# ScalarE scales the last doubling of the rotation tables, one softplus step moves ahead of a weight split, and the convolution statistics run one weight unit later

**Profiler page.** One profiled execution on the slowest core, in us unless ns is written; L12 is line 12 of the kernel. 1 busy time (PEld: TensorE's weight loads), 2 busy tenths in 40 slices (PEclk: granted clock), 3 DMA queues, 4 the chain that ended last, 5 costly groups with the idle time before them and its releaser, 6 DMA issues.

```text
span 1474.1 us, 20756 instructions
## 1 busy us (share of the span) xinstructions
PE 1444.2 (98%) x7688; PEld 1221.5 (83%) x7688; DVE 1267.1 (86%) x1546; ACT 921.1 (62%) x941; POOL 8.2 (1%) x28
## 2 busy tenths in 40 slices
PE   8999989999999999998999999999999999999998
PEld 7977778999989977776888888888888888888887
DVE  7999997866547878986889999999999999999997
ACT  6654535444345646445777777777777777777774
POOL 0000000000000000000000000000000000000000
PEclk9999999999999999999999999999999999999999
DMA  7553344565555433553999999999999999999993
GB/s 264 167 171 115 127 159 158 179 207 181 189 171 158 158 117 113 172 200 143 339 377 361 350 365 352 366 363 347 363 356 357 362 340 366 361 374 365 360 366 131
DMA packets 106308, 385.82 MB, mean 262 GB/s; under 512 B 6272, under 2 KB 48512, under 8 KB 72448
## 3 DMA queue, kind: packets, MB, share of 16 engines
q1 hardware_dynamic: 106240, 384.92, 72.8%
HBM read 383.84 MB, written 1.05 MB: 261 GB/s over the span
## 4 chain that ended last, share of the span: by engine, by line
PE 78%; DVE 7%; issue 1%; ACT 1%; DVEq 0%; POOLq 0%; POOL 0%; ACTq 0%
PE bank L1690 24%; PE bank L1692 24%; PE bank L1691 24%; DVE low L1157 1%; PE bank L2280 1%; PE bank L2227 1%; PE bank L2259 1%; PE bank L1769 1%; PE bank L1828 1%; PE bank L1950 1%; DVE bu L1134 1%; DVE low L1161 1%; ACT high L561 0%; PE bank L1709 0%; DVE tmp L1112 0%
## 5 line engine op out<-in xcount | busy, mean ns | idle before, releaser
L553 ACT ACTIVATE high<-raw 128x2048 fp32r<-128x2048 f32 x99 | 189.8, 1917 | 271.1 <-PE bank L1692 258.9
L1161 DVE TENSOR_TENSOR low<-raw,high 128x2048 fp32r<-128x2048 f32 x132 | 302.2, 2292 | 33.6 <-ACT high L561 33.2
L1161 DVE TENSOR_TENSOR low<-raw_odd,high 128x2048 fp32r<-128x2048 f32 x131 | 299.7, 2292 | 33.9 <-ACT high L561 33.5
L1690 PE MATMUL bank<-high,hT_hi 128*128 128x512 f32 (+1 forms) x848 | 317.8, 375 | 4.3 <-DVE low L1157 4.1
L1692 PE MATMUL bank<-low,hT_hi 128*128 128x512 f32 (+1 forms) x848 | 310.8, 367 | 0.0
L1691 PE MATMUL bank<-high,hT_lo 128*128 128x512 f32 (+1 forms) x848 | 310.7, 366 | 0.0
L1157 DVE TENSOR_TENSOR low<-raw,high 128x2048 fp32r<-128x2048 f32 x99 | 226.1, 2287 | 70.6 <-ACT high L553 70.4
L561 ACT ACTIVATE high<-raw 128x2048 fp32r<-128x2048 f32 x132 | 252.3, 1914 | 33.5 <-PE bank L1692 33.5
L561 ACT ACTIVATE high<-raw_odd 128x2048 fp32r<-128x2048 f32 x131 | 250.3, 1915 | 26.1 <-PE bank L1692 26.1
L1690 PE MATMUL bank<-high,ys_hi 128*128 128x512 f32 x504 | 198.5, 394 | 0.4 <-DVE low L1161 0.4
L1691 PE MATMUL bank<-high,ys_lo 128*128 128x512 f32 x504 | 196.9, 391 | 0.0
(11 more groups left out here) (304 smaller groups left out, 1828.0 us busy)
## 6 DMA issues: line engine op xcount, KB each, us to landing
raw<-moe_w_dram SPq DMA_DIRECT2D x132, 1024.0 KB, 5.0
raw_odd<-moe_w_dram SPq DMA_DIRECT2D x132, 1024.0 KB, 5.0
raw<-w_in_dram SPq DMA_DIRECT2D x50, 1024.0 KB, 5.1
raw<-ffn_w_dram SPq DMA_DIRECT2D x33, 1024.0 KB, 5.1
raw<-w_branch_dram SPq DMA_DIRECT2D x8, 1024.0 KB, 5.0
raw<-w_out_dram SPq DMA_DIRECT2D x8, 1024.0 KB, 4.9
X<-x_dram SPq DMA_DIRECT2D x2, 512.0 KB, 4.1
out_dram<-X SPq DMA_DIRECT2D x4, 256.0 KB, 3.0
```

What stands on the lines that cost most here:

```text
L553: act.activation(high[:, s, :], raw[:, s, :], ACT.Copy).then_inc(hi_ready[s], 1)
L1161: tt(low[:, kind, :], (raw, raw_odd)[odd][:, kind, :], high[:, kind, :].bitcast(F32), ALU.subtract).then_inc(moe_lo[kind], 1)
L1690: pe.matmul(dst, w[0], m[0], start=start, stop=False, skip_group_check=True)
```

**Timings so far.**

| | us |
|---|---|
| median of three runs | 1476.18 (1476.09 to 1478.52) |
| the profiled execution, its time | 1475.93 |
| the profiled execution, its span | 1474.1 |
| TensorE busy | 1444.2 (98%) |
| VectorE busy | 1267.1 (86%) |
| ScalarE busy | 921.1 (62%) |
| VectorE busy in 150 to 200 us (layer 0's mixer) | 49.27 of 50 |
| TensorE busy in 500 to 645 us (layer 1's mixer) | 144.65 of 145 |
| TensorE's wait for `low` at 194.7 us | 3.2 |
| TensorE's wait for `ys_lo` at 148.2 us | 1.8 |

**Reference program.**

```python
h = rms_norm(x, g_mix[i]); proj = h @ w_in[i]        # 1024 x 6404, split into the branches and the gates
# A: S5, a diagonal complex recurrence over the tokens (scan), then GELU and GLU
# B: forgetting attention (softmax);  D: stick-breaking attention:
log_beta = log_sigmoid(z); log_keep = where(past, log_sigmoid(-z), 0.0)
after = cumsum(log_keep, reverse=True) - log_keep
a = where(past, exp(log_beta + after), 0.0)
# C: depthwise convolution of width 31, then a LayerNorm over its 256 channels, then silu
merged = sum(sigmoid(gate_logit) * (ys @ w_branch[i]))
x = x + merged @ w_out[i]
```

**Patch.**

`scale_tables` on ScalarE writes pc times the first half of both tables into the second half, for one pair of state tiles in each of the steps u = 13 to 16. VectorE adds the other product in place with two `scalar_tensor_tensor` per tile (`s5_last_double`), where it made six `tensor_tensor` for the pair before. `s5_half_done` gives ScalarE its start signal and prepares the negated sine. `soft(0)` stands ahead of `low_of(18)` in both layers. On TensorE `conv_stat(0)` runs after the second unit of the gates, and `conv_stat(1)` after `fox_scores(0)`, in both layers.

```diff
--- before.py
+++ after.py
@@ -309,6 +309,8 @@
         a_exp = sem("a_exp")
         sb_out = sem("sb_out")
         s5_state = sem("s5_state")
+        s5_half = sem("s5_half")
+        s5_scaled = sem("s5_scaled")
         s5_y = sem("s5_y")
         gelu_in = sem("gelu_in")
         gelu_tanh = sem("gelu_tanh")
@@ -717,6 +719,16 @@
                                    accum_out=rs[:, 0, h, 0:1]).then_inc(p_exp, 1)
                     act.activation(sc[:, h % 2, P:3 * P], bank[6 + h % 2][:, P:3 * P], ACT.Exp, bias=mx[:, 0, h, 1:2],
                                    accum_out=rs[:, 0, h, 1:2]).then_inc(p_exp, 1)
+
+                def scale_tables(pair):
+
+                    if pair == 0:
+                        act.wait_ge(s5_half, 1)
+                    for t in range(2 * pair, 2 * pair + 2):
+                        for rot in (rot_c, rot_s):
+                            ins = act.activation(rot[:, t, SEQ // 2:], rot[:, t, 0:SEQ // 2], ACT.Copy,
+                                                 scale=s5p[:, 18, t:t + 1])
+                    ins.then_inc(s5_scaled, 1)
 
                 def take_p(h):
                     act.wait_ge(p_turned, NH * l + h + 1)
@@ -812,6 +824,8 @@
                         row_exp(3)
                     if u == 14:
                         take_p(2)
+                    if l == 0 and 13 <= u <= 16:
+                        scale_tables(u - 13)
                     if u == 15:
                         gates(2)
                         take_p(3)
@@ -1097,6 +1111,20 @@
                     step.mark(tt(pc, t14, t15, ALU.subtract))
                     step(ts(ps, t16, 2.0, None, ALU.mult))
 
+            def s5_half_done():
+
+                step.settle()
+                step(ts(t14, ps, -1.0, None, ALU.mult))
+                dve.tensor_copy(t15, pc).then_inc(s5_half, 1)
+
+            def s5_last_double(pair):
+
+                dve.wait_ge(s5_scaled, pair + 1)
+                n = SEQ // 2
+                for t in range(2 * pair, 2 * pair + 2):
+                    for rot, other, by in ((rot_c, rot_s, t14), (rot_s, rot_c, ps)):
+                        step.mark(stt(rot[:, t, n:], other[:, t, 0:n], by[:, t:t + 1], rot[:, t, n:], ALU.mult, ALU.add))
+
             class Scan:
 
 
@@ -1356,13 +1384,14 @@
                 row_norm(1)
                 if l == 0:
                     s5_double(64)
+                    s5_half_done()
                 low_of(15)
                 row_max_of(2)
                 row_norm(2)
                 row_max_of(3)
                 scan = [Scan(l, pair) for pair in range(ST // 2)]
                 if l == 0:
-                    s5_double(128, 0, 2)
+                    s5_last_double(0)
                 apply_gates(0, 0)
                 scan[0].first()
                 low_of(16)
@@ -1371,11 +1400,10 @@
                 scan[0].scans()
                 low_of(17)
                 scan[0].last()
+                soft(0)
                 low_of(18)
-                soft(0)
                 if l == 0:
-                    dve.wait_ge(s5_state, 1)
-                    s5_double(128, 2, 4)
+                    s5_last_double(1)
                 scan[1].first()
                 low_of(19)
                 ys_split(1, halves(bank[5]), 1.0)
@@ -1387,8 +1415,7 @@
                 low_of(21)
                 apply_gates(1, 1)
                 if l == 0:
-                    dve.wait_ge(s5_state, 2)
-                    s5_double(128, 4, 6)
+                    s5_last_double(2)
                 scan[2].first()
                 low_of(22)
                 scan[2].scans()
@@ -1397,8 +1424,7 @@
                 scan[2].last()
                 low_of(24)
                 if l == 0:
-                    dve.wait_ge(s5_state, 3)
-                    s5_double(128, 6, ST)
+                    s5_last_double(3)
                 scan[3].first()
                 scan[3].scans()
                 low_of(25)
@@ -2087,10 +2113,10 @@
                 turn_qk(0, 0)
                 turn_qk(0, 1)
                 gates(0, 0, 0)
+                gates(0, 0, 1)
                 conv_stat(0)
-                gates(0, 0, 1)
+                fox_scores(0)
                 conv_stat(1)
-                fox_scores(0)
                 gates(0, 1, 0)
                 turn_qk(1, 0)
                 turn_qk(1, 1)
```

**Predicted.** The prediction took VectorE, almost never idle, to set the end of layer 0's mixer and to have no idle time from layer 1's first soft step on. Sum: 1476.2 + 3.3 + 2.2 = 1481.7; predicted 1481.5 us, range 1477.5 to 1484.5.

**After the run.** Change in run time: +0.43%.

The changed kernel took 1483.54 us (median of seven runs, 1481.0 to 1485.36), the kernel before 1477.6 us (median of seven, 1475.92 to 1478.52). The ratio is 1.0043, 95% interval 1.0033 to 1.0053: slower by 0.43%, about 6.4 us. The profiled execution has a span of 1481.8 us, against 1474.1.

The account below looks back on a forecast made before the run.

Parts of the forecast that it names:

- the soft step ahead of the unit split: VectorE, both layers: the split falls behind the wait for ScalarE, costing 2.2 us in each layer.
- The gain on VectorE: Layer 0's mixer: a pair's last doubling falls from about 2.1 to 1.1 us; four pairs give back about 4 us.
- that makes 6.6 late: VectorE in layer 0: 3.3, 2.2 and 1.1 us late; three later doublings return 3.3, leaving +3.3 at the mixer's end.
- the first wait: Layer 0: VectorE, ready near 117.2, waits for ScalarE's first scaling until near 120.6 and finishes 3.3 us later.
- the third scaling: ScalarE, layer 0: it stands ahead of the logarithm and adds 1.1 us before the soft step.
- TensorE's 1.8 us wait: TensorE's wait for the convolution goes, so the first scaling ends 1.8 us earlier, near 120.6.
- VectorE's new wait: With the convolution statistics moved, VectorE waits about 1.2 us for the mean.
- The way to the other side: Tables scaled in time, split costs no wait, VectorE's 4 us come off TensorE's waits: 1472 us; faster by over 0.2%: 0.06.

**Why the prediction was right in direction and size, and which term was off.**

The forecast was 1481.5 us, 0.36% above the 1476.18 of before, within 1477.5 to 1484.5. Measured were 1483.54 us and a ratio of 1.0043 (1.0033 to 1.0053).

(The end of a mixer is taken here at TensorE's last transposition of the merged branches; the soft step is the start of `soft(0)`.)

**The main cause: VectorE asks for the first pair's scaled tables before ScalarE can deliver them.** On ScalarE `scale_tables(0)` stood behind a unit split, a copy and the exponentials. VectorE waited 3.08 us, TensorE then 4.99 us, the granted clock fell, and everything behind slipped. With that scaling put one step earlier and nothing else changed, the kernel took 1478.14 us, 1.0011 of the kernel before instead of 1.0043, and layer 0's mixer ended 5.18 us earlier. The forecast named this wait. It put the end of VectorE's first addition at 3.3 us later than before (121.8 against 118.5); 2.6 us came (121.10 against 118.48), as the scaling ended at 120.0 rather than 120.6.

**The second cause: the soft step ahead of the unit split.** The step waits for ScalarE's logarithm in any case, so the 2.2 us split of a weight unit that had filled the wait was done behind it. Forecast: 2.2 us in each layer. With the order alone changed the kernel took 1480.93 us, ratio 1.0032; layer 0's mixer ended 1.89 us later and layer 1's mixer added 2.15. This step held. The logic was one of a single in-order engine: idle time ahead of a fixed event is free room, and the change gave it away.

**The gain on VectorE was real and of the expected size.** A pair's last doubling went from 2.31 to 1.22 us, 1.09 less, forecast 2.1 to 1.1. But the first one is swallowed by the wait, and three times 1.09 is less than the delays.

**The term that was mis-sized: "that makes 6.6 late".** This is how late VectorE is in layer 0 once soft step and split are done, before the cheaper doublings give time back. The sum had 3.3 for the first wait, 2.2 for the split and 1.1 for the third scaling; measured were 7.8 us (the soft step 5.63 later, and the split). What it left out is TensorE's clock. In the 4.99 us without work it went from 2.4 to 1.2 GHz, and nine products were 0.43 us apart instead of 0.23, 1.8 us in all. They delay TensorE's signal that a weight unit is used, by it ScalarE's unit splits (129.59 against 125.11), and by these the logarithm. With TensorE kept busy in that wait by products whose results are not used, the clock stayed at 1.00 and layer 0's mixer ended 1.99 us earlier (the kernel took 1481.77 us, ratio 1.0030, with an interval that overlaps that of the changed kernel; the price of the clock is read from the trace). So 2.6 + 1.8 + 1.2 = 5.6 us at the soft step. Layer 0 thus cost 4.55 us instead of 3.3, layer 1 cost 2.07 instead of 2.2. That the total came so near is partly luck: the first wait was put 0.7 us too high and the clock's 1.8 us at nothing, two errors of opposite sign.

That the clock has just these two levels agrees with the Trainium skill, TensorE: Matmul & The Clock Gate, "What's actually happening": the gate passes half or all of the pulses, 1.2 or 2.4 GHz, and nothing in between. The trace shows 0.43 and 0.23 us for the same product.

The scaling's own size agrees with the Trainium skill too, VectorE: DVE Perf Modes, "The TRN2 errata", where a ScalarE operation from SBUF to SBUF costs 224 cycles plus one for each element; for 128 elements at 1.2 GHz that is 0.29 us, an estimate from that page, and the trace has the four operations 0.29 us apart.

**The convolution statistics got no price of their own, and alone they are not neutral.** The forecast counted TensorE's 1.8 us wait as gone and used it to put the first scaling 1.8 us earlier; it had VectorE's new wait as 1.2 us, and 0.81 us was measured. With only the statistics moved the kernel took 1478.25 us, ratio 1.0010 (1.0001 to 1.0020): TensorE spent its lead in a wait of 2.56 us for the gate product, where it had waited 0.28, and in the profiled execution the clock fell to 0.53 behind it. Together with the tables it seems to help instead, since it releases ScalarE's unit split earlier, as the forecast had it; no run has just these two parts. With the tables alone that split started at 117.61 us, VectorE waited 5.36 us for the scaling and the soft step came at 146.87; in the changed kernel these are 115.76, 3.08 and 144.57. The three parts alone move the end of layer 0's mixer by 4.68, 1.89 and 1.67 us, 8.2 in all, and together by 4.55. The prices of single parts don't add here.

**The way to the other side exists, but not in this order.** The forecast called it the case in which the tables are scaled in time and the moved split costs no wait, and put it at 1472 us. With the first scaling one step earlier and the soft step behind the split again, the kernel took 1475.46 us, ratio 0.9986 (0.9976 to 0.9995): faster, by less than the 4 us of VectorE's work. In its trace three doublings gave back 3.3 us, but the soft step came 1.90 us later than in the kernel before, as the third scaling still stands ahead of the logarithm on ScalarE (1.2 us) and the clock fell again.

Open: what decides whether the clock falls behind a wait of 1.7 to 2.6 us, and with it how much of the cost of the moved statistics belongs to every execution.

**What to carry to other kernels.**

When work goes from a full engine to one with idle time, ask at which point of the helper's program order it stands and what that order waits for there: the 62% busy ScalarE could not deliver 1.2 us of work in time, since a unit split (1.91 us), a copy and exponentials stood ahead of it. A step that waits for a fixed event should come after the independent work that fits into the wait. Price a new wait of TensorE with the slower products behind it, not by its length alone, where another engine then waits for these products: at 122 us they cost 1.8 us. A second drop in the changed kernel, at 156 to 160 us, where VectorE waited for nothing of TensorE's, is not needed to account for the end of the mixer: 5.63 for the soft step, 2.2 for the split and 3.3 given back make 4.5, and 4.55 us was measured.

**What the runs showed of the hardware that was not expected.**

A wait removed from TensorE may come back as a longer one further on, and the clock then makes it dearer: 1.81 and 0.28 us became a single wait of 2.56 us, and the soft step came 1.69 us later.

Whether the granted clock falls behind a wait is not decided by the wait's length alone. Two kernels that differ only in the order of two later steps each waited 1.82 us ahead of the same product; in one the clock stayed at 1.00, in the other it was 0.64 and then 0.51 in the two windows from 119 to 123 us. In layer 1 the changed kernel waited 1.70 us and the clock stayed at 1.00. The same kernel with unused products in layer 0, whose code in layer 1 is the same, waited 1.71 us and the clock fell to 0.50 and then 0.70. A drop whose products others waited for cost 1.4 to 1.8 us at layer 0's soft step. What decides it is not shown. Ten executions of one kernel, with mean granted clocks of 0.994 to 1.000, differed by 5.0 us, so a mark read from one trace may hold such a drop that another execution lacks.
